# Moving the decode stage's row work, its loads and its first block choice to other places of the program

## The chip, the cores and the metric

One Trainium2 chip with eight cores. Every core runs the same program on its own part of the batch: one prompt sequence of 2048 tokens and 16 of the 128 decode samples. Nothing is exchanged between cores. The time of a run is the device time of the slowest core in microseconds (us). A core has TensorE (PE in the rows; PEld are its weight loads), VectorE (DVE), ScalarE (ACT), GpSimd (POOL) and SyncE (SP). SP and POOL issue the DMA transfers here; POOL's can gather by an index and convert f32 to bf16 on the way.

## The reference

Two layers, each over a prompt and over one new token per decode sample:

```
h    = rmsnorm(x) @ w_in                      # 3096 columns
a    = conv_mixer(glu(a_val, a_gate))         # causal depthwise conv 31, layernorm, silu, 256x256
b    = pool_mixer(b_in)                       # trailing means over 2/4/8/16, grouped 64x64
k, v = 3 branches (compressed, selected, window), 2 kv heads, rope on 16 of 64 dims
comp = gelu(blocks of 32 rows, stride 16 @ w1) @ w2
o_c  = softmax(q k_comp) v_comp;  imp = probabilities summed per 64-row block
idx  = top_k(imp with first and last blocks forced, 8)
o_s  = softmax over the rows of the 8 chosen blocks
o_w  = softmax over the last 256 rows
y    = x + concat(a*silu(za), b*silu(zb), (g0 o_c + g1 o_s + g2 o_w)*silu(zc)) @ w_out
```

The prompt computes this with 16 query tiles of 128 rows. A decode sample has 2048 past rows in pages: the compressed branch reads all of them (`cache_cmp`), the selected branch 8 chosen blocks per kv head (`cache_slc`), the window branch 256 rows (`cache_win`).

## The kernel before

Each layer is written out by hand, per engine, in this order: *enter* (weights, the decode rows' projection), *phase A* (prompt projection, conv and pool mixers), *phase B* (prompt's compressed keys), *phase C* (prompt attention and output), and the *decode stage* (compressed, then selected and window branches of the 16 samples, then their output). A barrier of all engines stands before phase A, before the decode stage and after it. Inside a stage every engine has its own instruction list and they meet by semaphores only; what an instruction waits for holds back all that stands behind it on its engine. The issue of a DMA stands in that list too.

**Phase C** runs `c_step(qt)` for qt = -1 to 16. PE's list in a step is: the first compressed score unit of tile qt+1 (`'c'`, line 1748, which needs the tile's queries, `sp_c_queries`, four loads of `qT_d`), the window units of tile qt (`'w'`), the second `'c'`, the selected units (`'s'`, 2(qt+1) of them), the output product of tile qt-1 (`'y'`, line 1781), and the transpose of tile qt+1's block mask (`'n'`). Score units take three PSUM banks in turn, so a unit waits until the unit three places before it has been read (`pe_bank_free`). ACT takes exponentials (line 1859), DVE scales and adds, in the same order. In steps 1 to 5 a unit `'d'` is added: five pieces of the *decode rows* (the conv and pool mixers of the 16 samples): `pe_c_rows`, `act_c_rows`, `dve_c_rows` with k = 0 to 4, after `sp_sample_state` has loaded what they read and POOL has prepared it in `pool_sample_rows`. Piece 0 makes DVE sum the pool windows (line 1576) before it reads PE's result (line 1585).

SP's list in iteration qt of phase C: queries of tile qt+2, store of tile qt-1's result (`sp_c_store`, line 1692, waits for DVE's last addition), loads for tile qt+1 (`sp_c_rows`: `szc_d`, `mix_d`, and the residual rows `XTc` into the buffer that the store of tile qt-1 reads, so these wait until that store has landed). `sp_sample_state`, 23 loads, stands ahead of iteration 1.

POOL's `pool_sample_rows` ends with the first DMAs of the decode stage: `pool_gather(0, n)` fetches sample n's compressed cache, 128 rows of 4096 f32 (2.10 MB, stored as bf16); `pool_window(G)` fetches 1.05 MB. Gathers 0 to 4 are issued as soon as piece 0's variance is done, the two windows and gather 5 after piece 4, gather 6 in the last tile.

**Decode stage, compressed part.** Four groups G of four samples. Per sample PE transposes the gathered rows (line 2130, four times 8 transposes), ACT and DVE copy them out; `pe_q_products` then multiplies for the group (128 matmuls, line 2149), ACT and DVE make the gelu (`act_q_hidden`, `dve_q_hidden`), and `pe_q_attend` of a group stands behind the second sample's transposes of the next. After two groups the block choice of samples 0 to 7 (half 0) is made: `dve_t_rows`, `dve_t_shares`, then `dve_t_blocks` (lines 2324 to 2341: eight operations on 32 partitions), `pe_t_places` (line 2297) and `dve_t_places` (lines 2349, 2352), which writes the row numbers of the selected gathers 0 to 3. In the kernel before, blocks and places stand in group 3, at its first and second sample, and `pe_q_attend(2)` waits for the places.

**Decode stage, selected part.** Eight units u of two samples: gather (1, u) of 2.10 MB, transposes (line 2375), scores (2386), exponentials, values (2401). Gathers 0 to 3 need half 0's places, 4 to 7 half 1's, which come in unit 1. Six buffers hold gathered rows, so gather (1, u+4) waits for unit u as well. In layer 0 POOL also loads the next layer's `w_in` here, 8 pieces of 1.59 MB (line 316): pieces 0 to 4 when group 3's product is done, 5 to 7 when its attention is.

## Time and profile before

| | us |
|---|---|
| median of three runs (lowest, highest) | 1719.96 (1714.89, 1735.97) |
| the profiled execution | 1713.33 |
| span of its slowest core (core 7; fastest core 4) | 1711.8 (1689.1) |
| mean granted TensorE clock, core 7 | 0.882 |
| PE, DVE, ACT, POOL busy share | 76%, 49%, 50%, 24% |
| phase C, layer 0 and layer 1 | about 333 to 680 and 1194 to 1530 |
| decode stage, layer 0 and layer 1 | about 682 to 893 and 1532 to 1712 |

How to read the rows further down: times are us from the start of core 7's span. A row of a timeline is start, duration, engine, line, operation, output<-inputs, how many; in brackets the idle time of that engine just before and what ended it. Engine SPq is SP issuing DMAs; the duration is that of the issue. Overlapping matmuls (0.38 us each, a new one each 0.22 us at the full clock) are merged into one row per run. A row of waits is: waiting line <- releasing line, total us, times, longest. A row of the chain is start, duration, what. "DMA to landing" is from issue to the last byte. A row of windows is from:to, length, then busy us (instructions) of PE, PEld, DVE, ACT, POOL, then the granted TensorE clock (1.00 is 2.4 GHz, 0.50 is 1.2 GHz), mean busy share of the 16 DMA engines, GB/s.

### The profile page before, as it was taken

Reading aid. Unit: us, or ns where it says so; the run is one execution under the profiler, and the core shown is the slowest. Engines: PE = TensorE matmul, PEld = TensorE weight load, DVE = VectorE, ACT = ScalarE, POOL = GpSimd, SP = SyncE. Lnnn points to the kernel's source line nnn. Section 1 sums busy time; section 2 is a strip of 40 time slices with the busy share of each in tenths; the row PEclk is TensorE's granted clock in tenths of the full one; section 3 lists DMA queues with packets and bytes.
Section 4 is the critical chain, followed back from the end, with each engine's and each line's share of the span. In section 5 each row is a group of like instructions: output and inputs, shape, how many; then the busy total and the mean of one; then the engine's idle time right before and its main releaser. Section 6 shows DMA issues by size and latency. Waiting matters only on the chain.

```text
span 1711.8 us, 37086 instructions; the slowest of 8 cores (1689.1 to 1711.8 us)
## 1 busy us (share of the span) xinstructions
PE 1297.1 (76%) x11744; PEld 726.2 (42%) x11744; DVE 837.9 (49%) x2171; ACT 856.7 (50%) x1540; POOL 416.4 (24%) x556
## 2 busy tenths in 40 slices
PE   1779879756879998767157798797668899977775
PEld 0335434423335554555133354444233455545653
DVE  2456765556445542343024676665574554423432
ACT  2345344234658996444024453432346789963442
POOL 7644454412000000102013445535120000011110
PEclk9989899868889999897567998998688999998877
DMA  8936345659463223849934252355584622238484
GB/s 161 171 84 145 97 88 116 116 123 161 114 121 105 76 70 87 135 89 175 168 68 106 67 149 93 103 117 109 118 167 120 146 80 88 70 81 161 74 137 70
DMA packets 140291, 193.63 MB, mean 113 GB/s; under 512 B 49856, under 2 KB 115322, under 8 KB 133290
## 3 DMA queue, kind: packets, MB, share of 16 engines
q0 software_dynamic: 29888, 75.59, 28.0%
q1 hardware_dynamic: 110218, 115.67, 25.0%
q8 instruction: 105, 1.72, 0.4%
...
## 4 chain that ended last, share of the span: by engine, by line
PE 59%; DMA 11%; DVE 11%; issue 8%; ACT 4%; POOL 4%; SPq 3%; DVEq 0%; another core or an unknown queue 0%; ACTq 0%; POOLq 0%
PE ps L783 10%; PE ps L1812 6%; PE ps L1767 6%; PE ps L1781 6%; PE ps L865 6%; DMA arena<-cache_slc,arena 4%; PE ps L2149 4%; PE ps L2130 3%; DMA arena<-qT_d 3%; PE ps L1762 2%; PE ps L1769 2%; PE ps L795 2%; SPq L1668 2%; PE ps L788 1%; DMA y_p<-arena 1%
## 5 line engine op out<-in xcount | busy, mean ns | idle before, releaser
L1859 ACT ACTIVATE arena<-ps 128x512 bf16<-128x512 f32 (+8 forms) x788 | 434.7, 597 | 144.0 <-PE ps L1749 62.9
L1812 PEld LDWEIGHTS ps<-VX,arena 128*128 128x128 bf16 x2896 | 164.4, 98 | 180.7 <-issue 127.9
L1812 PE MATMUL ps<-VX,arena 128*128 128x65 bf16 x2896 | 207.8, 195 | 8.5 <-ACT arena L1859 4.9
L1767 PE MATMUL ps<-arena,KA 128*128 128x512 bf16 x544 | 203.9, 379 | 0.1
L783 PE MATMUL ps<-arena 128*128 128x512 bf16 x896 | 202.1, 384 | 0.0
L865 PE MATMUL ps<-arena 128*128 128x512 bf16 (+2 forms) x768 | 155.0, 359 | 12.5 <-SPq L242 6.2
L1781 PE MATMUL ps<-arena 128*128 128x512 bf16 x512 | 160.2, 386 | 3.8 <-DVE arena L1977 2.4
L783 PEld LDWEIGHTS ps<-arena 128*128 128x128 bf16 x896 | 86.8, 99 | 109.6 <-issue 13.4
L865 PEld LDWEIGHTS ps<-arena 128*128 128x128 bf16 x768 | 75.0, 99 | 87.2 <-issue 20.4
L2066 POOL DMA_INDIRECT KT<-cache_cmp,IDX x4 | 3.8, 960 | 373.7 <-PE ps L1812 356.5
L2130 PE MATMUL ps<-identb,arena 128*128 128x128 bf16 x896 | 71.9, 248 | 29.8 <-ACT arena L2227 17.2
L2227 ACT COPY arena<-ps 128x1024 bf16<-128x1024 bf16 x64 | 63.7, 1011 | 58.3 <-PE ps L2130 57.8
L747 PE MATMUL ps<-identb,arena 128*128 128x128 bf16 x256 | 25.5, 260 | 83.2 <-DVE arena L1131 79.4
L1762 PE MATMUL ps<-arena,KT 128*128 128x512 bf16 x180 | 76.4, 426 | 13.8 <-DVE arena L1585 7.8
L1028 POOL TENSOR_TENSOR arena<-arena,nhalf 128x14 f32<-128x14 f32 x32 | 83.2, 2601 | 4.8
L2130 PEld LDWEIGHTS ps<-identb,arena 128*128 128x128 bf16 x896 | 64.8, 113 | 37.2 <-issue 35.6
L1144 DVE TENSOR_TENSOR arena<-ps,arena 128x512 f32<-128x512 f32 x32 | 22.1, 692 | 98.2 <-POOL GT L1030 68.2
L1748 PE MATMUL ps<-arena,KC 128*7 128x512 bf16 (+15 forms) x64 | 28.2, 440 | 54.7 <-DMA arena<-qT_d 54.0
L2260 DVE COPY arena<-ps 128x1024 bf16<-128x1024 bf16 x64 | 43.8, 688 | 49.6 <-PE ps L2130 49.4
L2149 PE MATMUL ps<-arena,stage 64*64 64x508 bf16 x1024 | 61.0, 395 | 8.0 <-DVE arena L2260 6.7
L1131 DVE SCALAR_TENSOR_TENSOR arena<-stage,arena 128x1024 bf16<-128x1024 f32 x32 | 41.2, 1287 | 52.3 <-POOL arena L1018 51.9
L747 PEld LDWEIGHTS ps<-identb,arena 128*128 128x128 bf16 x256 | 20.4, 116 | 91.6 <-issue 88.9
...
## 6 DMA issues: line engine op xcount, KB each, us to landing
...
arena<-qT_d SPq DMA_DIRECT2D x128, 64.0 KB, 3.6
...
```

Of the source, the lines that this page charges most:

```text
L747: i = e.transpose(bfv(P.PS[0])[:, kc * 128:(kc + 1) * 128], P.hb[t % 2][:, kc * 128:(kc + 1) * 128], P.identb[:])
L783: i = e.matmul(ps[:, 0:BW], P.WINB[:, kc, c0:c0 + 128], HT[:, kc, :], start=kc == 0, stop=kc == 7)
L865: i = e.matmul(a_result(PS[1 + j], name), HT[:, kc, cols], a_columns(P, kc, name), start=kc == 0, stop=kc == 7)
L1028: e.tensor_tensor(HR, P.HV, P.nhalf[:, 0:1].to_broadcast([128, 14]), ALU.pow).then_inc(q.s, q.up((l, 'hr', t)))
L1762: i = e.matmul(b[:], P.KT2[:, 1, keys], P.QZ[qt % 3][g].rearrange("p a b -> p (a b)"), start=True, stop=mask is None)
L1767: i = e.matmul(b[:], P.KA[:, g, keys], P.QA[qt % 3][g].rearrange("p a b -> p (a b)"), start=True, stop=mask is None)
L1781: i = e.matmul(P.PS[6 + nb][:], P.MIXt[qt % 2][:, mc, :], P.WOUTB[:, mc, nb * 512:(nb + 1) * 512], start=mc == 0, stop=mc == 7)
L1812: i = e.matmul(bank[:, h4 * 65:(h4 + 1) * 65], pt[:, h4 * 128:(h4 + 1) * 128], P.VX[:, kt, 1 if kind == 'w' else 0, g, :], start=first and ...
L1859: e.activation(P.PT[C_PT[u]][0:rows, :], P.PS[C_BANK[u]][0:rows, :], AF.Exp, scale=0.125).then_inc(a.s, a.up((l, 'exp') + u))
L2130: i = e.transpose(ps[:, rr * 128:(rr + 1) * 128], P.AC[k][:, c0:c0 + 128], P.identb[:])
L2149: i = e.matmul(PS[2 + kv][og * 64:og * 64 + 64, 0:508].rearrange("p (s c) -> p s c", s=4), P.w1h[kv][pr, c, :], P.XT4[pr, kv, r, :, j:j + ...
L2227: e.copy(P.XT4[:, j // 2, 0:8, s, :], bfv(P.PS[q_bank(n, j)])[:, 0:1024].rearrange("p (r c) -> p r c", r=8)).then_inc(a.s, a.up((l, 'xt', ...
```

## The change

Five edits; no arithmetic is added or taken away.

1. The five decode-row pieces stand in steps 6 to 10 of phase C instead of 1 to 5 (`ROWS_AT = 6`), and their loads, `sp_sample_state`, behind iteration 4's store instead of ahead of iteration 1; the store of the rows (`sp_sample_rows`) stands in iteration 12 instead of 8.
2. Of POOL's first gathers only number 0 is issued at once. Numbers 1 to 4 wait for a window unit of steps 8, 9, 10 and 11, the two window loads for steps 12 and 13.
3. In SP's iteration the loads of tile qt+1 come ahead of the store of tile qt-1. The residual rows are taken out of `sp_c_rows` into `sp_c_x` with its own semaphore `c_x`: iteration qt loads those of tile qt, and only this load waits for a store, that of tile qt-2. DVE waits for it in `dve_c_rows_sum`.
4. Half 0's blocks and places are worked out in group 2: DVE does them behind its copies of the group's last sample and ahead of `dve_q_hidden(2)`; PE's `pe_t_places` stands after 56 of the 128 matmuls of group 2's product.
5. `w_in` pieces 5 to 7 stand in unit 2 of the selected part, behind gather (1, 6).

SP in phase C, layer 0: `qT_d` are queries, `xp` residual rows, `x<-arena` the stores, `pjs_d` to `c_hsel` the sample state. Before, from the end of the sample state through iteration 1; then the change, from the end of iteration 4 into iteration 5:

```order
L1451 DMA arena<-c_hsel 128x2
L1668 DMA arena<-qT_d 64x512 [waits pe_c2]
L1668 DMA arena<-qT_d 64x512 x3
L1692 DMA x<-arena 128x1024 [waits dve_c2]
L1682 DMA arena<-szc_d 128x4x128 [waits pe_c2,out_x0]
L1683 DMA arena<-mix_d 128x4x128
L1684 DMA arena<-xp 128x1024
```

```order
L1700 DMA arena<-xp 128x1024 [waits out_x0]
L1708 DMA x<-arena 128x1024 [waits dve_c2]
L1429 DMA arena<-pjs_d 16x3096
...
L1451 DMA arena<-c_hsel 128x2
L1676 DMA arena<-qT_d 64x512 [waits pe_c2]
L1676 DMA arena<-qT_d 64x512 x3
L1689 DMA arena<-szc_d 128x4x128 [waits pe_c2]
L1690 DMA arena<-mix_d 128x4x128
L1700 DMA arena<-xp 128x1024 [waits out_x1]
```

The wait on a store's landing (`out_x`) has moved from in front of all three loads to the last of them, and the 23 loads now stand ahead of the queries of tile 7.

POOL from the rows' last preparation to the last `w_in` piece, layer 0, before and then changed:

```order
L1498 TENSOR_TENSOR arena<-arena,nhalf 16x1 [waits pool_s]
L2066 DMA arena<-cache_cmp,IDX 128x4096 x5
...
L2072 DMA arena<-cache_win 128x8x256 [waits dve_s,pool_s]
L2072 DMA arena<-cache_win 128x8x256
L2066 DMA arena<-cache_cmp,IDX 128x4096
...
L316 DMA arena<-w_in 128x3096 [waits pe_q]
L316 DMA arena<-w_in 128x3096 x4
L316 DMA arena<-w_in 128x3096 [waits pe_q]
L316 DMA arena<-w_in 128x3096 x2
```

```order
L1498 TENSOR_TENSOR arena<-arena,nhalf 16x1 [waits pool_s]
L2087 DMA arena<-cache_cmp,IDX 128x4096
...
L2087 DMA arena<-cache_cmp,IDX 128x4096 [waits pe_c2] x4
L2093 DMA arena<-cache_win 128x8x256 [waits dve_s,pool_s,pe_c2]
L2093 DMA arena<-cache_win 128x8x256 [waits pe_c2]
L2087 DMA arena<-cache_cmp,IDX 128x4096
...
L2087 DMA arena<-cache_slc,arena 128x4096 [waits pe_k,dve_t]
L316 DMA arena<-w_in 128x3096 [waits pe_q]
L316 DMA arena<-w_in 128x3096 x2
```

Four gathers and two windows now each wait for PE's progress in phase C, and the last three `w_in` pieces stand behind the selected gather number 6.

PE at group 2's product in the decode stage, changed (before, line 2149's 128 matmuls stood in one piece and the 128x8 matmul, then line 2297, behind the transposes of group 3's first two samples):

```order
L2312 MATMUL ps<-arena 32x33 [waits dve_t]
L2173 MATMUL ps<-arena,stage 64x508 [waits act_q,dve_q]
L2173 MATMUL ps<-arena,stage 64x508 x55
L2318 MATMUL ps<-arena 128x8 [waits dve_t]
L2173 MATMUL ps<-arena,stage 64x508 x72
```

The places' matmul is now inside the product and waits there for DVE's choice of blocks.

```diff
--- before.py
+++ after.py
@@ -1496,8 +1496,7 @@
     e.tensor_scalar(P.ST[0:N, 2:3], P.ST[0:N, 1:2], 1.0 / 256, EPS, ALU.mult, ALU.add).then_inc(q.s, q.up())
     e.wait_ge(q.s, q.k)
     e.tensor_tensor(P.ST[0:N, 3:4], P.ST[0:N, 2:3], P.nhalf[0:N, 0:1], ALU.pow).then_inc(q.s, q.up(('sd', l)))
-    for n in range(ROW_ONCE):
-        pool_gather(e, P, l, 0, n)
+    pool_gather(e, P, l, 0, 0)
     NHS = P.NHS
     e.tensor_copy(NHS[0:N, :, 0:64], Q3).then_inc(q.s, q.up())
     for j, off in enumerate(KV_ROWS):
@@ -1506,9 +1505,15 @@
                       ).then_inc(q.s, q.up())
     e.tensor_copy(NHS[0:N, :, 320:384], PJ2[0:N, 2584:3096].rearrange("p (h d) -> p h d", d=64)).then_inc(q.s, q.up())
     e.tensor_copy(NHS[0:N, :, 384:387], PJ2[0:N, 2560:2584].rearrange("p (b h) -> p h b", b=3)).then_inc(q.s, q.up(('nhs', l)))
+    for n in range(1, ROW_ONCE):
+        at = ROWS_AT + 1 + n
+        e.wait_ge(P.pe_c2.s, P.pe_c2.at((l, 'sc', at, 'w', 1, at)))
+        pool_gather(e, P, l, 0, n)
     e.wait_ge(P.dve_s.s, P.dve_s.at((l, 'mix')))
     e.wait_ge(q.s, q.k)
     for G in range(2):
+        at = ROWS_AT + 6 + G
+        e.wait_ge(P.pe_c2.s, P.pe_c2.at((l, 'sc', at, 'w', 1, at)))
         pool_window(e, P, l, G)
     pool_gather(e, P, l, 0, ROW_ONCE)
     e.wait_ge(P.pe_c2.s, P.pe_c2.at((l, 'sc', NT - 1, 'w', 1, NT - 1)))
@@ -1620,6 +1625,9 @@
 
 
 
+ROWS_AT = 6
+
+
 def c_step(qt):
 
     now = 0 <= qt < NT
@@ -1641,8 +1649,8 @@
         out += sel
     if qt + 1 < NT:
         out.append((qt + 1, 'n'))
-    if 1 <= qt <= 5:
-        out.append((qt, 'd', qt - 1))
+    if ROWS_AT <= qt < ROWS_AT + 5:
+        out.append((qt, 'd', qt - ROWS_AT))
     return out
 
 
@@ -1678,10 +1686,18 @@
     g = P.c_load[pb]
     if qt >= 2:
         e.wait_ge(P.pe_c2.s, P.pe_c2.at((l, 'sc', qt - 2, 'y', 1)))
+    e.dma_start(out=P.SZCt[pb], in_=D['szc_d'][:, :, cols]).then_inc(g.s, g.dma())
+    e.dma_start(out=P.MIXt[pb][:, 0:4, :], in_=D['mix_d'][:, :, cols]).then_inc(g.s, g.dma((l, qt)))
+
+
+def sp_c_x(e, P, l, qt):
+    if qt >= NT:
+        return
+    pb = qt % 2
+    g = P.c_x[pb]
+    if qt >= 2:
         e.wait_ge(P.out_x[pb].s, P.out_x[pb].at((l, qt - 2)))
-    e.dma_start(out=P.SZCt[pb], in_=D['szc_d'][:, :, cols]).then_inc(g.s, g.dma())
-    e.dma_start(out=P.MIXt[pb][:, 0:4, :], in_=D['mix_d'][:, :, cols]).then_inc(g.s, g.dma())
-    e.dma_start(out=P.XTc[pb], in_=x_rows(D, l, qt)).then_inc(g.s, g.dma((l, qt)))
+    e.dma_start(out=P.XTc[pb], in_=x_rows(P.D, l, qt)).then_inc(g.s, g.dma((l, qt)))
 
 
 def sp_c_store(e, P, l, qt):
@@ -1701,12 +1717,15 @@
     sp_a_close(e, P, l)
     for qt in range(2):
         sp_c_rows(e, P, l, qt)
-    sp_sample_state(e, P, l)
+    sp_c_x(e, P, l, 0)
     for qt in range(1, NT + 1):
         sp_c_queries(e, P, l, qt + 2)
+        sp_c_rows(e, P, l, qt + 1)
+        sp_c_x(e, P, l, qt)
         sp_c_store(e, P, l, qt - 1)
-        sp_c_rows(e, P, l, qt + 1)
-        if qt == 8:
+        if qt == ROWS_AT - 2:
+            sp_sample_state(e, P, l)
+        if qt == ROWS_AT + 6:
             sp_sample_rows(e, P, l)
     for o in P.out_x:
         e.wait_ge(o.s, o.k)
@@ -1980,6 +1999,7 @@
 def dve_c_rows_sum(e, P, l, qt):
     d = P.dve_c2
     XT = P.XTc[qt % 2]
+    e.wait_ge(P.c_x[qt % 2].s, P.c_x[qt % 2].at((l, qt)))
     for nb in range(2):
         e.wait_ge(P.pe_c2.s, P.pe_c2.at((l, 'sc', qt, 'y', nb)))
         e.tensor_tensor(XT[:, nb * 512:(nb + 1) * 512], XT[:, nb * 512:(nb + 1) * 512], P.PS[6 + nb][:],
@@ -2002,8 +2022,9 @@
         if qt > 0:
             dve_c_rows_sum(e, P, l, qt - 1)
         dve_c_spread(e, P, l, qt + 1)
-        if 1 <= qt <= 5:
-            dve_c_rows(e, P, l, P.PS[C_BANK[(qt, 'd', qt - 1)]], qt - 1)
+        if ROWS_AT <= qt < ROWS_AT + 5:
+            k = qt - ROWS_AT
+            dve_c_rows(e, P, l, P.PS[C_BANK[(qt, 'd', k)]], k)
 
 
 
@@ -2083,9 +2104,6 @@
         e.wait_ge(P.pe_q.s, P.pe_q.at((l, 'u', NG - 1)))
         for kc in range(5):
             pool_w_in(e, P, l + 1, kc)
-        e.wait_ge(P.pe_q.s, P.pe_q.at((l, 'pv', NG - 1)))
-        for kc in range(5, 8):
-            pool_w_in(e, P, l + 1, kc)
     for u in range(NU):
         G = u // 2
         e.wait_ge(P.pe_k.s, P.pe_k.at((l, 'xt', u)))
@@ -2099,6 +2117,10 @@
             pool_window(e, P, l, G + 2)
         if u + 4 < NU:
             pool_gather(e, P, l, 1, u + 4)
+        if u == 2 and l + 1 < DEPTH:
+            e.wait_ge(P.pe_q.s, P.pe_q.at((l, 'pv', NG - 1)))
+            for kc in range(5, 8):
+                pool_w_in(e, P, l + 1, kc)
 
 
 
@@ -2141,6 +2163,8 @@
     if G > 0:
         e.wait_ge(P.act_q.s, P.act_q.at((l, 'u2', G - 1, 1)))
     for c in range(32):
+        if G == 2 and c == 14:
+            pe_t_places(e, P, l, 0)
         j, r = divmod(c, 16)
         for kv in range(2):
             for g in range(2):
@@ -2184,8 +2208,6 @@
         for s in range(4):
             pe_q_transposes(e, P, l, 4 * G + s)
             if s == 1 and G > 0:
-                if G == 3:
-                    pe_t_places(e, P, l, 0)
                 pe_q_attend(e, P, l, G - 1)
             if s == 2 and G == 2:
                 pe_t_rows(e, P, l, 0)
@@ -2260,16 +2282,15 @@
                 e.tensor_copy(P.XT4[:, j // 2, 8:16, s, :], bfv(P.PS[q_bank(n, j)])[:, 0:1024].rearrange("p (r c) -> p r c", r=8)).then_inc(d.s, d.up((l, 'xt', n, j)))
             if s == 1 and G == 0:
                 dve_sample_setup(e, P, l)
-            if s == 0 and G == 3:
-                dve_t_blocks(e, P, l, 0)
-            if s == 1 and G == 3:
-                dve_t_places(e, P, l, 0)
             if s == 1 and G > 0:
                 dve_q_keys(e, P, l, G - 1)
             if s == 1 and G == 2:
                 dve_t_rows(e, P, l, 0)
             if s == 2 and G == 2:
                 dve_t_shares(e, P, l, 0)
+        if G == 2:
+            dve_t_blocks(e, P, l, 0)
+            dve_t_places(e, P, l, 0)
         dve_q_hidden(e, P, l, G)
     dve_q_keys(e, P, l, NG - 1)
     dve_t_rows(e, P, l, 1)
@@ -2719,6 +2740,7 @@
     P.c_load = [P.sig('c_load%d' % i) for i in range(2)]
     P.out_glu = [P.sig('out_glu%d' % i) for i in range(2)]
     P.tap_move = [P.sig('tap_move%d' % i) for i in range(2)]
+    P.c_x = [P.sig('c_x%d' % i) for i in range(2)]
     P.out_x = [P.sig('out_x%d' % i) for i in range(2)]
```

## Rows read from the trace of the kernel before

**Rows 1.** The page, part 4: the chain that ended last, by line.
```profile
PE ps L783 10%; PE ps L1812 6%; PE ps L1767 6%; PE ps L1781 6%; PE ps L865 6%; DMA arena<-cache_slc,arena 4%; PE ps L2149 4%; PE ps L2130 3%; DMA arena<-qT_d 3%; PE ps L1762 2%; PE ps L1769 2%; PE ps L795 2%; SPq L1668 2%; PE ps L788 1%; DMA y_p<-arena 1%
```
**Rows 2.** Waits of PE from 1193 to 1360, layer 1's phase C.
```profile
PE ps L1748 <- DMA arena<-qT_d: 20.3, 2, 14.8
```
**Rows 3.** Timeline of PE, layer 0's phase C, at three waits.
```profile
386.73 0.59 PE L1762 MATMUL ps<-arena,KT 128*128 128x512 bf16 x1 [3.88 <-DVE arena L1585]
...
433.82 0.59 PE L1748 MATMUL ps<-arena,KC 128*47 128x512 bf16 x1 [17.11 <-DMA arena<-qT_d]
...
492.62 0.61 PE L1748 MATMUL ps<-arena,KC 128*71 128x512 bf16 x1 [11.62 <-DMA arena<-qT_d]
```
**Rows 4.** Timeline of SP in the same stage.
```profile
401.75 0.33 SPq L1692 DMA_DIRECT2D x<-arena  x1
...
417.05 12.51 SPq L1668 DMA_DIRECT2D arena<-qT_d  x4
```
**Rows 5.** Timeline of POOL in the same stage: the first of five gathers in a row.
```profile
390.08 1.14 POOL L2066 DMA_INDIRECT arena<-cache_cmp,IDX  x1 [0.19 <-issue]
```
**Rows 6.** Windows of two us after the wait that ended at 492.6.
```profile
493.00:495.00 2.00, 2.00 (x10) 0.81 (x9) 0.77 (x3) 0.71 (x2) 0.00 (x0) 0.50 0.08 25
495.00:497.00 2.00, 2.00 (x18) 1.08 (x16) 1.52 (x6) 1.61 (x4) 0.00 (x0) 0.77 0.02 5
```
**Rows 7.** SP: sample state's first and last load, layer 0, layer 1; two stores.
```profile
351.99 0.42 SPq L1429 DMA_DIRECT2D arena<-pjs_d  x1
...
368.52 0.43 SPq L1451 DMA_DIRECT2D arena<-c_hsel  x1
...
449.70 0.33 SPq L1692 DMA_DIRECT2D x<-arena  x1
...
464.85 0.33 SPq L1692 DMA_DIRECT2D x<-arena  x1
...
1210.47 0.42 SPq L1429 DMA_DIRECT2D arena<-pjs_d  x1
...
1224.42 0.43 SPq L1451 DMA_DIRECT2D arena<-c_hsel  x1
```
**Rows 8.** Line 1668's loads from 500 to 640: issue, and time to landing.
```profile
L1668 SPq DMA_DIRECT2D arena<-qT_d x24: 478/581/1025, 514.1 to 608.8; - x24
DMA to landing us min/median/max: 2.7/3.4/4.4
```
**Rows 9.** The gather issued alone at 651.2.
```profile
DMA to landing us min/median/max: 9.3/9.3/9.3
```
**Rows 10.** Timeline of POOL in the decode stage, layer 0, then layer 1.
```profile
767.68 0.94 POOL L2066 DMA_INDIRECT arena<-cache_slc,arena  x1 [26.24 <-DVE arena L2352]
...
1651.49 0.95 POOL L2066 DMA_INDIRECT arena<-cache_slc,arena  x1 [4.84 <-DVE arena L2352]
```
**Rows 11.** The chain in the decode stages: waits for gathers, and unit 7's transposes.
```profile
800.62 45.18 DMA arena<-cache_slc,arena
...
870.64 1.86 PE ps L2375 x16
...
1665.05 21.82 DMA arena<-cache_slc,arena
```
**Rows 12.** Window with no transfer, ahead of the selected gathers of layer 0.
```profile
756.00:760.00 4.00, 1.00 (x18) 0.83 (x15) 2.23 (x4) 3.63 (x7) 0.00 (x0) 1.00 0.00 0
```
**Rows 13.** The chain in layer 0's compressed part: products of groups 1, 2, 3.
```profile
724.57 7.12 PE ps L2149 x128
...
748.46 7.12 PE ps L2149 x128
...
776.24 7.12 PE ps L2149 x128
```
**Rows 14.** Timeline of DVE: the block choice's first and last operation.
```profile
762.00 0.17 DVE L2324 TENSOR_TENSOR arena<-ps,arena 32x33 f32<-32x33 f32 x1
...
765.04 0.28 DVE L2341 TENSOR_TENSOR arena<-arena 32x128 f32<-32x128 f32 x1
```

## The prediction

> **What bounds the kernel now.** I read the chain of waits first. Most of it is TensorE, but two entries are not work: waits for the selected gathers (`cache_slc`, 4% of the span, some 68 us) and for the queries' loads (`qT_d`, 3%, some 51 us), and SP's issue of those loads (line 1668, 2%) goes with them [rows 1]. The change touches the stages with these entries and no other, so I then read them one by one, and take phase A and the projections as they are.
>
> *Phase C.* PE waits for queries twice in layer 0, 17.11 and 11.62 us [rows 3], and twice in layer 1, 20.3 us in all with 14.8 the longest, so 14.8 and 5.5 [rows 2]. Together 49.0 us. Why the queries are late is to be seen on SP and POOL: at 390.08 POOL issues five gathers in a row [rows 5]; the store issued at 401.75, the loads that wait for its landing and then the four query loads, 12.51 us of issue instead of four times 0.58, end far behind the moment PE wants them [rows 4, 8]. Each such wait also costs clock. After the one that ended at 492.6 PE runs at 0.50 and then 0.77 of full speed in the next two windows and only then at 1.00 [rows 6]: (0.5 x 2.0) + (0.23 x 2.0) is 1.5 us, and the 0.4 us ahead of the first window add 0.2: 1.7 us a wait.
>
> *Decode stage.* In layer 0 the chain stands 45.18 us on the gather issued at 800.62, and unit 7, the last, begins at 870.64; in layer 1 it stands 21.82 us on the last gather [rows 11]. In layer 0 the transfer engines are what is full: from the first selected gather at 767.68 [rows 10] to 870.6, 8 gathers of 2.10 MB, 8 pieces of 1.59 MB and 2 windows of 1.05 MB are read, 31.6 MB in 102.9 us, 0.307 MB/us. Ahead of it they stand still: no byte moves from 756 to 760 [rows 12], and POOL waits for the places until 767.68.
>
> **The change, part by part.**
>
> *Queries' waits in phase C (edits 2 and 3).* A gather alone takes 9.3 us from issue to landing [rows 9]. Spread out, one gather is issued a few us into each of the steps 8 to 11, which have more selected units than step 5 and so last longer than its 15.2 us [rows 7]; the queries for the next step are issued ahead of it and wanted at the step's end. Even if they moved only once the gather had landed they would be in time, also in step 13, where a window and a gather follow each other (9.3 plus half a gather's data). And the store's landing holds only the residual rows. So all four waits go, with their clock: 49.0 + 4 x 1.7 = **55.8 us** gained. Bounds: nothing (the wait comes back in steps 8 to 13) and 55.8.
>
> *The decode rows (edit 1).* Piece 0 costs a wait of 3.88 us on DVE's line 1585, and the next matmuls run at the half rate, 0.59 us [rows 3]. The three PSUM banks turn in the same way in step 7, and DVE reaches the pool sums no earlier relative to PE, so this wait of about 3.9 + 1.7 us moves and does not go: 0 us. Bounds: 2 x 5.6 gained, if later steps hide it, and as much lost, if PE finds DVE late twice. The other four pieces are short on every engine; their cover is DVE's and ACT's idle time beside a PE that is busy, and if that were gone they would cost about 1 us each.
>
> *The sample state's loads (edit 1) are a new wait.* 23 loads are issued in SP's list behind the store of tile 3, ahead of the queries of tile 7. Their issue took from 1210.47 to 1224.85 in layer 1, 14.4 us, and 17.0 in layer 0, from 351.99 [rows 7]. Let T be the issue of tile 3's store. Queries 7 are issued from T + 0.4 + 14.4 = T + 14.8 on, the fourth 0.6 x 3 later, T + 16.6, and land 3.4 us after that [rows 8], T + 20.0. PE wants them when step 5 ends: that step lasted 15.2 us, from the store at 449.70 to the one at 464.85 [rows 7], and its successor's first unit comes 0.4 us after: T + 15.6. So PE waits **4.4 us** at the start of step 6, long enough for the clock to fall as after the 3.88 us one: 6.1 us in each layer, **12.2 us** lost. Bounds: with every load at the shortest issue of the rows, 0.42 us, they take 10 us and nothing is waited for; with 17.0 us and a landing as late as in the loaded stretch (12.5 us of issue for four loads) the wait is over 15 us. I take layer 1's 14.4, because neither gathers nor other loads run beside it in step 5.
>
> *The first block choice (edit 4).* From the end of a group's product to the start of the next one takes 748.46 - 731.69 = 16.8 us ahead of group 2 and 776.24 - 755.58 = 20.7 ahead of group 3 [rows 13]; the difference, 3.9 us, is the block choice on DVE (762.00 to 765.32, [rows 14]) with PE's wait for it. In the product this has cover: DVE is free from about 748.2, so the choice is ready at 751.5, and the 57th matmul comes at 748.46 + 56/128 x 7.12 = 751.6. I take 0.7 us for the places' own f32 matmul and the change of operands in the middle of the product, so 3.2 us gained a layer on PE. If DVE were later, PE would wait inside the product for just that.
>
> *Layer 0's selected gathers.* The places are there at about 753, and the first gather is issued at 753.7 instead of 767.68: 14.0 us. The transfer engines are idle there, gathers 2 and 3 follow as group 3's first two samples are transposed (about 761 and 763), each before the pair ahead of it is through at 6.8 us a gather, and the five `w_in` pieces before all four are. From there the engines are full until the last gather, with the same 31.6 MB: unit 7 begins **14.0 us** earlier. The three `w_in` pieces behind gather 6 change who waits when (units 4 to 6 come up to 15 us earlier still), but all three still stand ahead of gather 7, so this edit alone brings 0. Bounds: 0, if something else sets unit 7, and 14.6, the whole time POOL idled less the landing of the last compressed gathers.
>
> *Layer 1's.* Gathers 0 to 3 are early in either kernel. Gather 4 at 1651.49 waits for half 1's places [rows 10], which follow the compressed part, and from it the four gathers and two windows take until 1686.9: 10.5 MB in 35.4 us, 0.297 MB/us, again full. So the end moves with the places: **3.2 us**. The 14 us head start of gathers 0 to 3 brings nothing here.
>
> *Sum*: 55.8 - 12.2 + 14.0 + 3.2 = 60.8 us. Against the profiled execution's 1713.3 that is 1652.5. The median of the runs shown is 6.6 us above that execution, the lowest run 1.6; I forecast **1653 us**.
>
> **The rivals.**
>
> *A. No new wait.* SP issues the 23 loads in about 10 us with nothing beside them. For it: the single issues of 0.42 us. Against: both layers took longer. Then 1653 - 12 = 1641. Chance 0.17.
>
> *B. The new wait is a large one.* The loads fill the queue, so that queries 7 meet them as queries 5 met the gathers. For it: the issue of 12.51 us [rows 4]. Against: it is far less data than the five gathers' 10.5 MB. Then queries 7 land at about T + 17.4 + 12.5 = T + 29.9, a wait of 14.3 us instead of 4.4: 1653 + 2 x 9.9 = 1673. Chance 0.15.
>
> *C. Layer 0's head start is given back* in the selected part: 1653 + 14 = 1667. For it: the chain there has other entries than the gathers; against: the rate, which is full from the first gather to the last. Chance 0.09.
>
> *D. The spread gathers hold up every step: slower.* In steps 7 to 13, seven steps a layer with a gather or window, queries or residual rows (which are now loaded a step later and which DVE waits for) would land too late. With the wait of 11.62 + 1.7 = 13.3 us in each of the 14 steps this is 186 us lost, 1653 + 186 = 1839; with layer 1's shorter 5.5 + 1.7 it is 101, 1754. It decides from 60.8/14 = 4.3 us a step on. Against it: a gather alone lands in 9.3 us [rows 9], and the loads in the quiet stretch in 3.4, with over 15 us to go. Chance 0.03.
> The Trainium skill (DMA: Bandwidth & Descriptors, Queues, rings and completion order) says that a transfer engine takes turns between the queues that have work, packet by packet; by it every load of a step shares the engines with the gather for as long as that runs, spreading protects nobody, and D is the case where this sharing is dearer than a step's slack. By that same rule alone a load beside one gather would take twice its quiet time, which would leave the sum as it is; the row of 12.51 us of issue shows more than twice.
>
> *E. It doesn't do what it says*: queries stay late for another reason in steps 3 and 6, and only the decode stage gains: 1713 - 17 + 12 = 1708. Against it: SP's rows show the two causes, and both are removed. Chance 0.05.
>
> **How the numbers follow.** My forecast has 0.51, with its own range 1645 to 1665: piece 0 moves it by up to 11 either way, but likelier by less. With A it reaches down to 1636, with B and C up to 1676; D and E, and the outer part of B, lie outside, under 0.2. So 1636 to 1676. A measurement of this kernel can tell about 2% from no change, 34 us: faster by more holds up to 1686. The forecast, A, B and C lie there, 0.92; E is within 2%; D is slower. I say faster 0.91, same 0.06, slower 0.03.
>
> **What would show it.** In the profile after: no wait of PE on `qT_d` in steps 3, 4 and 7; one at the start of step 6, of 4 to 5 us, with SP's 23 issues ahead of it; the 3.9 us wait on DVE's line 1585 now at step 7's start; granted clock 1.00 in steps 3 to 5. PE's stretch from product 2 to product 3 near 17 us, and under 0.5 us of wait for the choice inside product 2. POOL's first selected gather 14 us earlier against the start of the decode stage, the transfer engines without a gap from there, and unit 7 of layer 0 about 188 - 14 = 174 us after the stage's start at 682.5; in layer 1 only 3 us earlier. Wrong would be the whole if stores or residual rows held DVE in steps 8 to 13, or if PE's busy share there fell.

## The result, and the profile after

| us | before | after |
|---|---|---|
| median (lowest, highest), 4 runs each on one chip | 1717.74 (1714.89, 1735.97) | 1660.18 (1656.59, 1663.30) |
| the profiled execution; slowest core | 1713.33; core 7 | 1656.59; core 6 |
| span of the slowest core, median of the eight | 1711.8, 1702.6 | 1654.9, 1647.2 |

The ratio is 0.967 with an interval of 0.964 to 0.970: faster, 7 us above the forecast of 1653 and inside its range. In some executions some of the cores are granted 0.81 of the clock for 50 to 300 us of a stage and run longer; such runs are left out of all ratios, and such cores out of the stage times below. PE's busy share rose from 76 to 78%. Of the chain's two entries that were not work [rows 1], the queries are gone from the list, and the selected gathers have shrunk; a window load has come in:

```profile
PE ps L783 10%; PE ps L1800 7%; PE ps L1831 7%; PE ps L1786 6%; PE ps L865 5%; PE ps L2152 4%; PE ps L2173 4%; DMA arena<-cache_win 3%; PE ps L1781 2%; PE ps L1788 2%; PE ps L795 2%; DMA arena<-cache_slc,arena 1%; PE ps L788 1%; PE ps L1818 1%; PE ps L1767 1%
```

A stage is read here on POOL's list, from its first operation to the next stage's. Core 7, for which the sum was made, and the median of the eight cores:

| us | phase C, layer 0 | decode, layer 0 | phase C, layer 1 | decode, layer 1 |
|---|---|---|---|---|
| forecast of the change | -26.0 | -14.0 | -17.6 | -3.2 |
| core 7 | -28.1 | -13.8 | -18.4 | -4.5 |
| median of the cores | 343.1 to 320.8: -22.3 | 209.3 to 199.0: -10.3 | 336.0 to 318.8: -17.2 | 179.3 to 174.4: -4.9 |

For core 7 the sum promised too little, 60.8 us where its span fell by 67.7. For the time it promised too much, because core 6, which had shorter query waits before, is now the slowest. Within these totals several terms are off. The medians of one kernel differ from execution to execution: the changed kernel, run again as f1, has 320.3, 198.2, 318.1 and 177.1 us, so layer 1's decode stage is known to 3 us only, the others to about one.

**Phase C.** Rows of waits of PE, core 6, layer 0 and then layer 1:

```profile
PE ps L1767 <- DMA arena<-qT_d: 12.2, 2, 6.5
PE ps L1781 <- DVE arena L1590: 2.1, 1, 2.1
...
PE ps L1767 <- DMA arena<-qT_d: 5.2, 1, 5.2
PE ps L1781 <- DVE arena L1590: 2.1, 1, 2.1
```

The other 5.6 us of layer 0 are a wait at the stage's start, at 345, which the kernel before has too (4.98 us on core 7). What is left is the wait that edit 1 makes: 6.5 and 5.2 us here, 4.7 to 6.8 on all cores. SP's rows of layer 0 (start, duration, what):

```profile
423.27 0.38 SPq L1708 DMA_DIRECT2D x<-arena  x1
423.70 0.42 SPq L1429 DMA_DIRECT2D arena<-pjs_d  x1
...
436.96 0.43 SPq L1451 DMA_DIRECT2D arena<-c_hsel  x1
437.49 2.43 SPq L1676 DMA_DIRECT2D arena<-qT_d  x4
```

The 23 loads took 437.49 - 423.70 = 13.8 us, and the queries landed 3.3 us after their issue. PE's rows at that wait and at the decode rows' first piece, with the idle time in brackets, and the clock in windows around the latter:

```profile
443.24 0.60 PE L1767 MATMUL ps<-arena,KC 128*63 128x512 bf16 x1 [6.55 <-DMA arena<-qT_d]
...
465.69 0.58 PE L1781 MATMUL ps<-arena,KT 128*128 128x512 bf16 x1 [2.11 <-DVE arena L1590]
```

```profile
457.00:465.00 8.00, 6.58 (x55) 3.11 (x52) 6.32 (x12) 4.67 (x9) 0.00 (x0) 1.00 0.34 77
465.00:469.00 4.00, 3.31 (x19) 1.74 (x20) 3.17 (x12) 1.52 (x3) 0.76 (x2) 0.57 0.65 246
```

So the wait for DVE fell from 3.88 [rows 3] to 2.11 us, and the clock still falls behind it (0.57 in these four us, 1.7 us lost).

**Decode stage, layer 0.** It begins at 657.85. POOL's DMAs, with the idle time ahead of them:

```profile
727.25 0.94 POOL L2087 DMA_INDIRECT arena<-cache_slc,arena  x1 [11.92 <-DVE arena L2373]
...
736.68 0.94 POOL L2087 DMA_INDIRECT KT<-cache_slc,arena  x1 [7.25 <-PE ps L2152]
739.86 0.94 POOL L2087 DMA_INDIRECT arena<-cache_slc,arena  x1 [2.24 <-PE ps L2188]
758.09 2.74 POOL L316 DMA_DIRECT2D arena<-w_in  x5 [17.29 <-PE ps L2173]
...
782.05 1.71 POOL L316 DMA_DIRECT2D arena<-w_in  x3
786.94 0.90 POOL L2093 DMA_DIRECT2D arena<-cache_win  x1 [3.00 <-PE ps L2407]
```

The first selected gather comes 69.4 us into the stage, 85.3 before [rows 10]: 15.9 us earlier. But POOL then stands until product 3 is done (line 2173), and the four gathers are through before that. In the kernel before the same five pieces came 783.91 - 682.4 = 101.5 us into the stage, here 100.2:

```profile
783.91 2.73 POOL L316 DMA_DIRECT2D arena<-w_in  x5 [11.67 <-PE ps L2149]
```

The transfer engines of the changed kernel, in the last column but one:

```profile
752.00:754.00 2.00, 2.00 (x38) 1.05 (x30) 0.00 (x0) 0.00 (x0) 0.00 (x0) 1.00 1.05 221
754.00:756.00 2.00, 0.86 (x17) 0.50 (x20) 0.00 (x0) 0.00 (x0) 0.00 (x0) 1.00 0.19 37
756.00:758.00 2.00, 1.52 (x30) 0.58 (x18) 0.00 (x0) 0.33 (x1) 0.00 (x0) 1.00 0.00 0
758.00:760.00 2.00, 0.00 (x0) 0.00 (x0) 0.69 (x1) 2.00 (x5) 1.92 (x4) 1.00 0.13 25
```

They are idle for some 5 us. PE in group 2's product and behind it, at unit 4, at the last window and at the stage's last product:

```profile
722.35 3.22 PE L2173 MATMUL ps<-arena,stage 64*64 64x508 bf16 x56 [0.87 <-DVE arena L2282]
725.50 0.38 PE L2318 MATMUL ps<-arena 32*128 32x8 f32 x2
725.81 4.08 PE L2173 MATMUL ps<-arena,stage 64*64 64x508 bf16 x72
...
735.02 0.84 PE L2152 MATMUL ps<-identb,KT 128*128 128x128 bf16 x8 [3.69 <-ACT arena L2249]
735.66 3.38 PE L2152 MATMUL ps<-identb,arena 128*128 128x128 bf16 x32
...
796.59 1.87 PE L2396 MATMUL ps<-identb,arena 128*128 128x128 bf16 x16 [9.08 <-DMA arena<-cache_slc,arena]
...
829.01 1.01 PE L2434 MATMUL ps<-identb,arena 128*128 128x128 bf16 x8 [11.71 <-DMA arena<-cache_win]
...
848.71 6.56 PE L2578 MATMUL ps<-arena 128*16 128x512 bf16 x16 [0.73 <-DVE arena L2625]
```

PE does not wait for the places. The last window load, issued at 786.94 behind the three `w_in` pieces, takes 41.83 us in the chain and lets PE stand 11.71 us. In the kernel before, PE's long wait of this part was for gather 4:

```profile
846.04 1.86 PE L2375 MATMUL ps<-identb,arena 128*128 128x128 bf16 x16 [34.87 <-DMA arena<-cache_slc,arena]
```

Unit 7 (line 2396) begins at 833.85, 176.0 us into the stage; it was 870.64 - 682.4 = 188.2. The stage's last product (line 2578) begins 190.9 us after the stage's start; before it was 885.52 - 682.4 = 203.1 on core 7.

### The profile page after: what moved, and what is told of

Its sections match the earlier page's. It is cut to its first block, busy times and chain, and to the rows that moved or that the text cites. A ratio compares the mean times of both kernels' runs of the same rounds, so it can differ in the third digit from the quotient of the medians.

```text
span 1654.9 us, 37130 instructions; the slowest of 8 cores (1635.9 to 1654.9 us)
## 1 busy us (share of the span) xinstructions
PE 1296.9 (78%) x11744; PEld 727.3 (44%) x11744; DVE 832.1 (50%) x2171; ACT 855.9 (52%) x1540; POOL 418.8 (25%) x556
## 4 chain that ended last, share of the span: by engine, by line
PE 61%; DVE 11%; issue 8%; DMA 8%; ACT 5%; POOL 4%; SPq 3%; DVEq 0%; ACTq 0%; POOLq 0%
PE ps L783 10%; PE ps L1800 7%; PE ps L1831 7%; PE ps L1786 6%; PE ps L865 5%; PE ps L2152 4%; PE ps L2173 4%; DMA arena<-cache_win 3%; PE ps L1781 2%; PE ps L1788 2%; PE ps L795 2%; DMA arena<-cache_slc,arena 1%; PE ps L788 1%; PE ps L1818 1%; PE ps L1767 1%
## 5 line engine op out<-in xcount | busy, mean ns | idle before, releaser
L783 PEld LDWEIGHTS ps<-arena 128*128 128x128 bf16 x896 | 86.5, 98 | 108.2 <-issue 11.3
L865 PEld LDWEIGHTS ps<-arena 128*128 128x128 bf16 x768 | 75.5, 100 | 90.4 <-issue 24.2
L2087 POOL DMA_INDIRECT arena<-cache_cmp,IDX x28 | 26.9, 962 | 216.2 <-PE ps L1831 106.1
L1800 PEld LDWEIGHTS ps<-arena 128*128 128x128 bf16 x512 | 44.9, 99 | 33.2 <-issue 19.3
```

The source lines that it names most:

```text
L783: i = e.matmul(ps[:, 0:BW], P.WINB[:, kc, c0:c0 + 128], HT[:, kc, :], start=kc == 0, stop=kc == 7)
L865: i = e.matmul(a_result(PS[1 + j], name), HT[:, kc, cols], a_columns(P, kc, name), start=kc == 0, stop=kc == 7)
L1800: i = e.matmul(P.PS[6 + nb][:], P.MIXt[qt % 2][:, mc, :], P.WOUTB[:, mc, nb * 512:(nb + 1) * 512], start=mc == 0, stop=mc == 7)
```

## The experiments

Three series, e1 to e4, e5 to e8 and f1 to f3, each on a chip of its own, with the kernel before beside them. The changed kernel was timed beside the last series only, as f1. So e1 to e8 are compared with it by stage times, which are those of one profiled execution each: medians over the cores, their number in brackets where it is not eight. By whole runs e3, e4, e7 and e8 (ratios 0.963 to 0.967) cannot be told from the changed kernel's 0.967.

| us | C, 0 | decode, 0 | C, 1 | decode, 1 | last product of decode, 0 |
|---|---|---|---|---|---|
| before | 343.1 | 209.3 | 336.0 | 179.3 | 201.2 |
| changed | 320.8 | 199.0 | 318.8 | 174.4 | 190.2 |
| e1_order_only | 330.9 | 199.8 | 329.0 | 177.4 | |
| e2_spread_only | 321.0 (6) | 200.9 | 321.0 | 177.0 | |
| e3_queries_first | 311.8 (4) | 197.5 (4) | 312.2 (6) | 177.2 (6) | |
| e4_weights_last | 319.6 (6) | 187.6 | 317.7 | 177.0 | 179.6 |
| e5_weights_together | 321.5 (6) | 200.1 | 318.4 | 176.9 | 191.4 |
| e6_choice_in_group3 | 320.6 | 208.0 | 318.2 | 180.7 | 199.9 |
| e7_rows_early | 314.4 (2) | 199.0 | 314.5 | 177.0 | |
| e8, both | 313.1 (4) | 189.1 | 311.4 | 178.6 | |
| f1, changed again | 320.3 (6) | 198.2 | 318.1 | 177.1 | 190.2 |
| f2, both again | 311.5 (4) | 188.5 | 311.1 (4) | 179.1 | 180.4 |
| f3_all_weights_last | | 194.4 | 311.0 | 177.0 | 170.8 |

The last column counts from the stage's start; in f3 no core is left for phase C of layer 0. All edits are made in the changed kernel.

**e1_order_only**: the first gathers and the windows lose their waits for PE (edit 2 undone), SP's new order stays.

```diff
     for n in range(1, ROW_ONCE):
-        at = ROWS_AT + 1 + n
-        e.wait_ge(P.pe_c2.s, P.pe_c2.at((l, 'sc', at, 'w', 1, at)))
         pool_gather(e, P, l, 0, n)
 ...
     for G in range(2):
-        at = ROWS_AT + 6 + G
-        e.wait_ge(P.pe_c2.s, P.pe_c2.at((l, 'sc', at, 'w', 1, at)))
         pool_window(e, P, l, G)
```

> The changed kernel with POOL's gathers 1 to 4 and the two windows issued without their waits for steps 8 to 13: five gathers in a row again, now at the start of step 7, but with SP's new order. If the burst of gathers is what makes the queries late (theory G), 10.5 MB keep the transfer engines full for some 35 us, the queries of tile 10 land behind them, and PE waits 5 to 15 us in step 9 and a few us at the windows: 15 to 35 us slower than the changed kernel, 1675 to 1695 us. If SP's order was the cause (theory S: the store's landing held the queries' issue), the time stays within 5 us of the changed kernel's 1660.

1689.89 us, ratio 0.982 (0.974 to 0.990); 10 us more in each phase C. Core 6, layer 0: the first and the last of POOL's five gathers, SP's rows behind them, PE's waits:

```profile
457.17 1.13 POOL L2083 DMA_INDIRECT arena<-cache_cmp,IDX  x1 [0.19 <-issue]
...
466.31 0.94 POOL L2083 DMA_INDIRECT arena<-cache_cmp,IDX  x1 [0.30 <-issue]
```

```profile
470.09 4.31 SPq L1704 DMA_DIRECT2D x<-arena  x1
474.49 17.18 SPq L1672 DMA_DIRECT2D arena<-qT_d  x4
```

```profile
PE ps L1763 <- DMA arena<-qT_d: 14.5, 2, 10.1
```

With SP's order as it is now, five gathers in a row still hold four query loads for 17.18 us at their issue, and PE waits 10.1 us there, at the start of step 9, beside the 4.3 us for the sample state. So the burst by itself makes queries late. But phase C is still 12.2 and 7.0 us shorter than in the kernel before. There layer 0 had two waits for queries, of 9.4 to 18.2 and of 4.7 to 11.6 us over the cores; here five gathers cost one of 4.9 to 11.1, and the two windows and the gather behind them cost none. The gathers now come in step 7 instead of 2, where the steps are longer, and the queries no longer stand behind loads that wait for a store's landing (in [rows 4] 15.3 us passed from the store's issue to the queries'). Which of the two saved these 12.2 and 7.0 us no run separates.

**e2_spread_only**: the gathers stay spread, SP's old order is back (edit 3 undone).

```diff
-    sp_c_x(e, P, l, 0)
+        sp_c_x(e, P, l, qt)
     for qt in range(1, NT + 1):
         sp_c_queries(e, P, l, qt + 2)
+        sp_c_store(e, P, l, qt - 1)
+        sp_c_x(e, P, l, qt + 1)
         sp_c_rows(e, P, l, qt + 1)
-        sp_c_x(e, P, l, qt)
-        sp_c_store(e, P, l, qt - 1)
```

> The changed kernel with SP's old order in an iteration: queries, store, then residual rows that wait for the store's landing, then the other loads; gathers stay spread. Theory G: without a burst a store lands in about 3 us, SP stands for these 3 us a step and nobody waits: within 5 us of 1660. Theory S: the queries are issued behind the landing and PE waits in many steps: 20 us or more slower, above 1680.

1684.39 us, which by itself is where theory S put it. But in the profiled execution its two longest cores, 6 and 7 (1680.0 and 1675.1 us), had a mean clock of 0.86, and the others took 1635.0 to 1662.3. The stages say theory G: 0.2 us more in phase C of layer 0 and 2.2 in layer 1. PE waits for queries at no further step; the one wait behind the stage's start is that of step 6, in layer 0 7.2 to 7.8 us where it was 4.7 to 6.8. Once the gathers are spread, SP's order is worth about a microsecond a layer.

**e3_queries_first**: the sample state is loaded behind tile 7's queries.

```diff
         sp_c_queries(e, P, l, qt + 2)
+        if qt == ROWS_AT - 1:
+            sp_sample_state(e, P, l)
         sp_c_rows(e, P, l, qt + 1)
         sp_c_x(e, P, l, qt)
         sp_c_store(e, P, l, qt - 1)
-        if qt == ROWS_AT - 2:
-            sp_sample_state(e, P, l)
```

> The changed kernel with the 23 sample-state loads behind the queries of tile 7 in iteration 5, not ahead of them. If the wait at the start of step 6 (6.5 us in layer 0 and 5.2 in layer 1 on the slowest core) is the issue time of these loads, it goes in both layers with its clock: 12 to 15 us faster than the changed kernel, about 1647. Rival: the wait moves on, to the block of loads and the store that now stand behind the 23 issues, or to the queries of tile 8: 0 to 4 us faster.

1661.61 us, ratio 0.964 (0.957 to 0.970). SP, core 6, layer 0:

```profile
434.37 2.99 SPq L1676 DMA_DIRECT2D arena<-qT_d  x4
437.41 0.58 SPq L1429 DMA_DIRECT2D arena<-pjs_d  x1
...
449.37 0.44 SPq L1451 DMA_DIRECT2D arena<-c_hsel  x1
```

No wait for queries is left behind the stage's start, and phase C is 9.0 and 6.6 us shorter. The waits removed were 6.5 and 5.2 us (core 6), so the clock gave back some 2.5 and 1.4 more. That is 15.6 us in all, just above the 12 to 15 expected.

**e4_weights_last**: the last three `w_in` pieces stand behind gather (1, 7) instead of (1, 6).

```diff
-        if u == 2 and l + 1 < DEPTH:
+        if u == 3 and l + 1 < DEPTH:
```

> The changed kernel with input-weight pieces 5 to 7 behind the last selected gather (unit 3) instead of behind gather 6 (unit 2); layer 0 only. Theory W: these 4.8 MB, some 16 us of full transfer engines, stand ahead of window 3 and gather 7, which are what PE waits for at the end; behind them they flow beside PE's last units, of which some 15 us are left: 9 to 14 us faster than the changed kernel, about 1649. Rival: the next layer's first products then wait for the weights, or the units before were the bound: 0 to 3 us.

1660.45 us, ratio 0.967 (0.960 to 0.973). Layer 0's decode stage is 11.4 us shorter and its last product 10.6 us earlier. The stage behind it is 1.8 us longer (299.0 to 300.8), but e8, with the same edit, has 298.7 there, so it need not be the edit's price. On core 6 PE's wait for the last window fell to 2.66 us, and one of 3.03 for gather 7 follows:

```profile
813.62 0.61 PE L2434 MATMUL ps<-identb,arena 128*128 128x128 bf16 x8 [2.66 <-DMA arena<-cache_win]
...
819.42 1.87 PE L2396 MATMUL ps<-identb,arena 128*128 128x128 bf16 x16 [3.03 <-DMA arena<-cache_slc,arena]
```

**e5_weights_together**: all eight pieces ahead of gathers 4 to 7, as before (edit 5 undone).

```diff
         for kc in range(5):
             pool_w_in(e, P, l + 1, kc)
+        e.wait_ge(P.pe_q.s, P.pe_q.at((l, 'pv', NG - 1)))
+        for kc in range(5, 8):
+            pool_w_in(e, P, l + 1, kc)
 ...
-        if u == 2 and l + 1 < DEPTH:
-            e.wait_ge(P.pe_q.s, P.pe_q.at((l, 'pv', NG - 1)))
-            for kc in range(5, 8):
-                pool_w_in(e, P, l + 1, kc)
```

> The changed kernel with edit 5 undone: all eight weight pieces in one place, ahead of the selected gathers 4 to 7. My prediction put edit 5 at nothing by itself: the same bytes stand ahead of gather 7. Then within 2 us of 1660. Rival (theory W'): pieces 5 to 7 where the change put them also hold window 3, which PE needs ahead of unit 6's scores; undone, window 3 and gather 7 land as they did before and 2 to 5 us come back, about 1657; or the units 4 to 6 bunch up behind the later gather 4 and it is 3 to 8 us slower.

1681.61 us, ratio 0.977 (0.965 to 0.990): the decode stage of layer 0 is 1.1 us longer and its last product 1.2 us later, hardly more than the 0.8 us by which the changed kernel's own two executions differ. Edit 5 is worth a microsecond at most.

**e6_choice_in_group3**: blocks and places back in group 3 (edit 4 undone).

```diff
-        if G == 2 and c == 14:
-            pe_t_places(e, P, l, 0)
 ...
             if s == 1 and G > 0:
+                if G == 3:
+                    pe_t_places(e, P, l, 0)
                 pe_q_attend(e, P, l, G - 1)
 ...
+            if s == 0 and G == 3:
+                dve_t_blocks(e, P, l, 0)
+            if s == 1 and G == 3:
+                dve_t_places(e, P, l, 0)
 ...
-        if G == 2:
-            dve_t_blocks(e, P, l, 0)
-            dve_t_places(e, P, l, 0)
```

> The changed kernel with edit 4 undone: the first block choice in group 3 again. My working: layer 0 loses the head start of its first selected gather, 14 to 16 us of which the trace after gave back about 4 by a gap in front of the weight pieces, so 10 to 14 us; layer 1 loses 3 us: 13 to 17 us slower than the changed kernel, about 1675. Rival (the gain in the decode stage came from the order of the weights): 3 to 6 us slower.

1690.10 us, ratio 0.984 (0.971 to 0.998). Core 6, decode stage from 669.6:

```profile
753.27 0.94 POOL L2087 DMA_INDIRECT arena<-cache_slc,arena  x1 [26.24 <-DVE arena L2374]
...
757.00 0.94 POOL L2087 DMA_INDIRECT arena<-cache_slc,arena  x1 [0.30 <-issue]
769.99 2.73 POOL L316 DMA_DIRECT2D arena<-w_in  x5 [12.05 <-PE ps L2171]
```

The first gather is back at 83.7 us, and the last product at 199.9, 9.7 us later than with the edit. The four gathers here are issued 13 us ahead of the `w_in` pieces and last longer than that, so the transfer engines have no gap: of the 14.3 us of earlier start (83.7 to 69.4) about 5 are what the gap takes back. In layer 1 the stage is 3.6 to 3.8 us longer than in e4, e5, e7 and f1 (6.3 longer than in the changed kernel's first execution). Together that is 12.6 to 12.8 us, a little less than the 13 to 17 expected.

**e7_rows_early**: decode rows in steps 1 to 5 again and their loads ahead of iteration 1 (edit 1 undone); the gathers and windows wait for the same steps as in the changed kernel.

```diff
-        at = ROWS_AT + 1 + n
+        at = 7 + n
 ...
-ROWS_AT = 6
+ROWS_AT = 1
 ...
     sp_c_x(e, P, l, 0)
+    sp_sample_state(e, P, l)
 ...
-        if qt == ROWS_AT - 2:
-            sp_sample_state(e, P, l)
```

> The changed kernel with edit 1 undone: decode rows in steps 1 to 5 and the sample state ahead of iteration 1; gathers 1 to 4 and the windows keep their steps 8 to 13. My working: the wait for the queries of tile 7 (5 to 6.5 us, and its clock, 1.7) goes in both layers; the wait on DVE's line 1590, 2.1 us at step 7, becomes 3.9 with a fall of the clock at step 2, so 3.5 us come back a layer: 6 to 10 us faster than the changed kernel, about 1652. Rival (moving the rows was itself worth something, because DVE is short of time in steps 1 and 2): 0 to 10 us slower.

1670.56 us, ratio 0.964 (0.952 to 0.975). Phase C is 6.4 (two cores) and 4.3 us (eight) shorter than in the changed kernel; 6 to 10 had been expected for both. Core 3, the wait for DVE in layer 1:

```profile
PE ps L1780 <- DVE arena L1590: 3.9, 1, 3.9
```

And layer 0, from the store of tile 3 to step 6's first unit (line 1766), with the decode rows' last piece (line 1554) ahead of it:

```profile
422.75 0.38 SPq L1708 DMA_DIRECT2D x<-arena  x1
...
436.94 0.38 PE L1554 MATMUL ps<-arena 128*16 128x256 bf16 x2
...
437.69 0.38 PE L1766 MATMUL ps<-arena,KC 128*63 128x512 bf16 x1
```

This undoes both effects of edit 1: no wait for queries (the 6.5 and 5.2 us with their clock), and the wait for DVE at 3.9 instead of 2.1 us. The edit as made costs about 5 us a layer; with e3's place for the loads it gains 2.

**e8_queries_first_weights_last**: the edits of e3 and e4 together.

> The changed kernel with the edits of both e3 (queries of tile 7 ahead of the sample state) and e4 (weight pieces 5 to 7 behind the last gather). They touch different stages, so by my theories their gains add: 20 to 28 us faster than the changed kernel, about 1636. If either gain only moves a wait, the sum falls short by that one.

1652.31 us, ratio 0.963 (0.953 to 0.973); 7.7 and 7.4 us less in the two phases C and 9.9 in layer 0's decode stage, but 4.2 more in layer 1's: 20.8 us, at the low end of the 20 to 28 expected.

**f1_changed_again** and **f2_both_again**, the changed kernel and e8's, without an edit, side by side on one chip.

> The changed kernel itself, so that the next two kernels are timed beside it on one chip. Ratio to the kernel before as it was, 0.967 +- 0.01, and stage times near 321, 199, 319 and 174 us (phase C and decode stage of layer 0, then of layer 1; medians over the cores).

> Queries of tile 7 ahead of the 23 loads, and the last three w_in pieces behind gather 7. If both gains of the earlier runs are real and add, it is 8 us shorter in each phase C and 10 in layer 0's decode stage than the changed kernel on this chip, 24 to 26 us in all, ratio to before about 0.952. If the 8 us in phase C belonged to less disturbed cores, the two kernels differ by 10 us and only in the decode stage.

f1: 1678.30 us, ratio 0.972 (0.962 to 0.981). f2: 1656.28 us, ratio 0.954 (0.943 to 0.964). Stage by stage the two differ by 8.8, 9.7 and 7.0 us, less 2.0 in layer 1's decode stage: 23.5 us, just under the 24 to 26 expected, and the medians by 22.0, 1.3%. The two intervals overlap only between 0.962 and 0.964, and f2's slowest run behind its ratio (1661.71) is faster than f1's fastest (1677.47). Why layer 1's decode stage is some 2 us longer in e8 and f2 is open; it is not in f3.

**f3_all_weights_last**: f2, and all eight pieces behind gather (1, 7).

```diff
-    if l + 1 < DEPTH:
-        e.wait_ge(P.pe_q.s, P.pe_q.at((l, 'u', NG - 1)))
-        for kc in range(5):
-            pool_w_in(e, P, l + 1, kc)
 ...
-            for kc in range(5, 8):
+            for kc in range(8):
                 pool_w_in(e, P, l + 1, kc)
```

> As the kernel with both edits, and all eight w_in pieces of 1.59 MB stand behind gather 7. Theory 1 (the transfer engines set the end of layer 0's selected part): the five pieces' 7.9 MB, 26 us at 0.307 MB/us, no longer stand ahead of gathers 4 to 7, the decode stage of layer 0 falls from about 188 to that of layer 1, 177 us, where TensorE sets it, and no idle gap of POOL for product 3 is left. The pieces then end later: 12.7 MB behind three gathers of 2.1 MB and a window, 66 us after gather 7's issue at some 137 us of the stage, 203 us after its start, so the next layer's first projection waits some 15 to 25 us and the sum of the two stages is 5 to 10 us longer than with three pieces behind. Theory 2 (the order of the last units, not the data, is what the three moved pieces mended): the decode stage stays at 187 to 190 us, and only the wait in the next stage is added.

1663.04 us, ratio 0.961 (0.954 to 0.969). Layer 0's stage was expected at 177 us by theory 1 and is at 194.4. The last product comes 9.6 us earlier than in f2, so the data ahead of gathers 4 to 7 still set the selected part: theory 1. But the stage is 5.9 us longer. Core 0, whose stage began at 653.2: PE's last row of it and its first of the next, ACT's first there, and three windows between:

```profile
820.40 5.59 PE L2574 MATMUL ps<-arena 128*16 128x512 bf16 x16 [0.73 <-DVE arena L2621]
848.62 0.35 PE L541 MATMUL ps<-identb,arena 16*128 16x16 bf16 x8 [22.63 <-DVE arena L468]
```

```profile
843.20 1.05 ACT L396 ACTIVATE arena<-arena 16x1024 bf16<-16x1024 f32 x1 [26.96 <-POOLq L242]
```

```profile
834.00:838.00 4.00, 0.00 (x0) 0.00 (x0) 0.00 (x0) 0.00 (x0) 0.00 (x0) 0.50 0.96 161
838.00:842.00 4.00, 0.00 (x0) 0.00 (x0) 0.00 (x0) 0.00 (x0) 0.00 (x0) 0.50 0.43 87
842.00:844.00 2.00, 0.00 (x0) 0.00 (x0) 0.00 (x0) 0.80 (x1) 0.00 (x0) 0.50 0.00 0
```

The wait that I had put in the next stage (which is not longer, 299.0) stands at the barrier, inside this stage: POOL comes last to it (line 242), when the transfers have run dry, although no semaphore of these pieces is waited for there.

## Why the prediction held, and where its steps did not

*Both query waits caused by the gathers: held.* They stood at the starts of steps 4 and 7, the queries of tiles 5 and 8 (not in steps 3 and 6, as rival E has it). They are gone, and nothing came back in steps 8 to 13: between 485 and 600 the 21 query loads landed in 4.8 us in the middle and 5.2 at most, against 3.4 in the quiet stretch [rows 8], and rival D's steps did not appear. Spreading is worth 10 us a layer with the rest in place (e1), and with it in place SP's order a microsecond (e2). The remaining 12 and 7 us between e1 and the kernel before came from the later steps or the order; how they share it is open. The Trainium skill (DMA: Bandwidth & Descriptors, Queues, rings and completion order) has a transfer engine take turns between queues with work, packet by packet. By that a load beside one gather would lose at most its own quiet time, and the trace agrees (4.8 against 3.4 us). Five gathers in a row cost more than that: the issue alone of one query load took up to 7.4 us there (e1).

*The new wait at step 6: right place, mis-sized.* 4.4 us were forecast; 4.7 to 6.8 were measured, 6.8 and 6.1 on core 7, so 16.3 us instead of 12.2 with the clock. The issue (13.8 us) and the landing (3.3) were as taken; the time until PE wants the queries was not. I took step 5's length before, 15.2 us. On core 6 PE began to wait 443.24 - 6.55 - 423.27 = 13.4 us after the store at 423.27, not 15.6, and the queries were there 20.0 us after it, as forecast. Step 5 no longer holds the decode-row piece that it held when I read its length. e7, which has the piece there again, shows what that is worth: PE comes to the unit 437.69 - 422.75 = 14.9 us after the store, so 1.5 of the 2.2 us are the piece's and 0.7 stay open. e3 shows the whole price of the wait, 9.0 and 6.6 us.

*The wait for the decode rows "moves and does not go": missed in part.* It moved to step 7 and its clock with it, but shrank from 3.88 to 2.11 us, and e7 brings 3.9 back. That is 3.5 us gained for both layers where I had 0; the gain was inside the bounds and excluded by my claim that DVE reaches the pool sums no earlier relative to PE.

*Phase C's sum on core 7*: 55.8 - 16.3 + 3.5 = 43.0, measured 46.5; 3.5 us are not explained. The sum leaves out three short waits for DVE (1.66 us at 402.1, 1.86 at 1227.7, 1.66 at 1261.8) that core 7 had before and has no more.

*The block choice: direction right, PE's stretch mis-sized.* The choice has the cover that was claimed: it ends at 725.05 + 0.28 = 725.3, the matmul for the places begins at 725.50, and PE waits for nothing.

```profile
725.05 0.28 DVE L2362 TENSOR_TENSOR arena<-arena 32x128 f32<-32x128 f32 x1
```

From the end of product 2 at 729.9 to product 3 at 748.88 it is 19.0 us, 1.7 less than before and not 3.9: behind the 3.69 us wait on ACT the next 32 transposes took 3.38 us. Behind the same wait in the stretch that I took as a model, before product 2 on core 7 of the kernel before, they took 2.16, at clock 1.00; here the clock is 0.56:

```profile
736.79 2.16 PE L2130 MATMUL ps<-identb,arena 128*128 128x128 bf16 x32 [3.68 <-ACT arena L2227]
```

```profile
735.00:737.00 2.00, 1.98 (x21) 2.00 (x22) 1.05 (x2) 0.98 (x2) 0.32 (x1) 0.56 1.10 160
```

Layer 1's gain by e6 is nevertheless about 3.7 us, near the forecast 3.2.

*Layer 0's head start: the step that failed is "the five `w_in` pieces before all four are [through]".* I had the first gather 14.0 us earlier, it was 15.9. But the pieces wait for product 3, at 758, which came only 1.3 us earlier in the stage than before, and the four gathers were through at about 755. So the pipe was not "full from there": the gap of some 5 us took back a third, as e6 shows. From the first gather to unit 7 it took 833.85 - 727.25 = 106.6 us for the same 31.6 MB, 102.9 before; without the gap the rate is near the one forecast (31.6 MB in 101.6 us, 0.311 MB/us). Unit 7 begins 176.0 us into the stage where 174 was forecast. What is left, 11.0 us in the last product (201.2 to 190.2), is short of 14.0; the last product then took 6.56 us where 5.05 had been enough, at a lower clock behind the waits, hence 10.3 in the stage.

*Edit 5 "brings 0": held* (1.1 us, e5). What PE waits for did change: before, it stood 34.87 us for gather 4 and 2.29 for gather 7; after, 9.08 us for gather 4 and 11.71 for the last window, which came behind the three pieces. That the pieces "still stand ahead of gather 7" was read right, and was worth more than the rest of the edit: one place further it is 11.4 us (e4).

*The slowest core.* The sum was worked out on core 7, whose waits of 28.7 us in layer 0 were near the largest (14.0 to 29.4 over the cores). There it was 6.9 us too small: 67.7 us went, 60.8 were forecast, 2.9 of the rest lies outside the four stages. But core 7 is not the slowest any more; core 6 lost only 46.3 us and ends 10.8 us later. That a change which removes waits of different size moves the slowest core less than the one on which it is reckoned was in none of my cases. The two errors go opposite ways and partly cancel in the 1653 us, so that the time came out within 7 us is in part luck.
